# Last down product by feature halves, tile 0's residual and results put in its banks by VectorE, last one-hots made by GpSimd, expert 13's read moved

## What was changed

- The down product of expert 15 has a function of its own, `last_down`: all three passes for features 0 to 511, then all three for features 512 to 1023, with a semaphore for each half. ScalarE reads each half on its own semaphore.
- For tile 0, ScalarE's residual and TensorE's identity product are left out. VectorE adds the two parts of `y_back`, then writes ALPHA times the residual plus that sum into the tile's two banks (`first_residual`), ahead of the last results' remainders.
- The eight one-hot matrices of experts 14 and 15 (128 x 128 each) are made by GpSimd instead of VectorE, once the last gate/up product is done.
- ScalarE reads the result of expert 13 ahead of rounding the down weights of expert 14 instead of behind it. The reads of expert 14's hidden rows (rounded part and remainder) also stand ahead of that rounding, and ahead of VectorE's remainder of those weights.
- TensorE's `open_banks(4, 7)` in the first tile's sum stands behind the last products instead of between.

Left out of the diff below: the semaphores' declarations, the counts of waits in the path for more than 128 rows and in the layer norm, and a renamed register.

```diff
...
@@ -607,25 +608,22 @@
             def first_tile_sum(layer):
 
 
-                pe.wait_ge(s_ax, NT * layer + 1)
+                pe.wait_ge(s_y0, layer + 1)
                 pe.wait_ge(s_lhot, 2 * (layer + 1))
                 pe.wait_ge(s_llo, 4 * layer + 2)
                 for half in range(2):
                     place_rows(0, half, near_hot, (near_hi, near_lo), False)
-                pe.wait_ge(s_y0, layer + 1)
                 for half in range(2):
-                    add_results(0, half)
+                    pe.wait_ge(s_llo, 4 * layer + 3 + half)
+                    place_rows(0, half, last_hot, (last_hi, last_lo), True).then_inc(s_ysum, 1)
                 if layer == 0:
                     pe.wait_ge(s_taps, 1)
                 open_banks(4, 7)
-                pe.wait_ge(s_llo, 4 * (layer + 1))
-                for half in range(2):
-                    place_rows(0, half, last_hot, (last_hi, last_lo), True).then_inc(s_ysum, 1)
 
             def tile_sum(layer, t):
 
 
-                pe.wait_ge(s_ax, NT * layer + t + 1)
+                pe.wait_ge(s_ax, (NT - 1) * layer + t)
                 for half in range(2):
                     place_rows(t, half, near_hot, (near_hi, near_lo), False)
                     if layer == 1 or t < NT - 1:
@@ -915,12 +913,33 @@
                                            ident[:, :])
                     ins.then_inc(s_htr, 1)
 
+                def last_down():
+
+                    hi, lo = w_hi[:, 0, :], w_lo[:, 0, :]
+                    pe.wait_ge(s_ht, E + c0)
+                    pe.wait_ge(s_dhi, E + c0)
+                    pe.wait_ge(s_llo, 4 * layer + 2)
+
+                    def part(half, a, w, first, last):
+                        for k in range(2):
+                            at = slice(k * D + half * CG, k * D + (half + 1) * CG)
+                            ins = pe.matmul(ps[:, 5 + half, :], a[:, k, :], w[:, at], start=first and k == 0,
+                                            stop=last and k == 1)
+                        return ins
+
+                    for half, done in enumerate((s_dn0, s_dn)):
+                        part(half, h_hi, hi, True, False)
+                        if half == 0:
+                            pe.wait_ge(s_dlo, E + c0)
+                        part(half, h_hi, lo, False, False)
+                        if half == 0:
+                            pe.wait_ge(s_hlo, E + c0)
+                        part(half, h_lo, hi, False, True).then_inc(done, 1)
+
                 def down(e, j, turn, left):
                     pe.wait_ge(s_ht, e + (c0 + 1))
                     pe.wait_ge(s_dhi, e + (c0 + 1))
-                    if e == E - 1:
-                        pe.wait_ge(s_llo, 4 * layer + 2)
-                    elif e >= 1:
+                    if e >= 1:
                         pe.wait_ge(s_ye, e + (E - 2) * layer)
 
                     def part(a, w, first, last):
@@ -931,7 +950,7 @@
                                                 stop=last and k == 1)
                         return ins
 
-                    hi, lo = (dn_hi, dn_lo) if left > 1 else (w_hi[:, 0, :], w_lo[:, 0, :])
+                    hi, lo = dn_hi, dn_lo
                     part(h_hi, hi, True, False)
                     pe.wait_ge(s_hlo, e + (c0 + 1))
                     part(h_lo, hi, False, False)
@@ -945,7 +964,8 @@
 
                 def step(e, j, turn, left):
                     if left == 1:
-                        open_banks(0, 1, 2).then_inc(s_open, 1)
+                        open_banks(0, 1).then_inc(s_open, 1)
+                        open_banks(2)
                     hidden_T(e, j)
                     if left == 1:
                         open_banks(3).then_inc(s_open, 1)
@@ -957,7 +977,10 @@
                         tokens_T(e + 2, (j + 2) % 4)
                     if left > 1:
                         gate_up(e + 1, (j + 1) % 4, (0, 1) if left > 2 else (0,))
-                    down(e, j, turn, left)
+                    if left == 1:
+                        last_down()
+                    else:
+                        down(e, j, turn, left)
                     if left == 2:
                         gate_up(e + 1, (j + 1) % 4, (1,))
 
...
@@ -1263,11 +1287,10 @@
                 return act.activation(ps[:, 2 * t:2 * t + 2, :], x_back[:, t, :].rearrange("p (b n) -> p b n", b=2),
                                       ACT.Copy, scale=ALPHA)
 
-            def first_residuals(layer):
+            def second_residual(layer):
                 act.wait_ge(s_xb, 16 * (layer + 1))
-                for t in range(2):
-                    act.wait_ge(s_open, 3 * layer + t + 1)
-                    residual_in_bank(t).then_inc(s_ax, 1)
+                act.wait_ge(s_open, 3 * layer + 2)
+                residual_in_bank(1).then_inc(s_ax, 1)
 
             def last_residuals(layer):
                 act.wait_ge(s_open, 3 * layer + 3)
@@ -1323,8 +1346,11 @@
                                        scale=gate_slot[:, E - 2:E - 1]).then_inc(s_lhi, 1)
 
                 def last_result_hi():
-                    act.wait_ge(s_dn, E - 1 + (c0 + 1))
                     for half in range(2):
+                        if half == 0:
+                            act.wait_ge(s_dn0, layer + 1)
+                        else:
+                            act.wait_ge(s_dn, E + c0)
                         act.activation(last_hi[:, 2 * half:2 * half + 2, :],
                                        ps[:, 5 + half, :].rearrange("p (c n) -> p c n", c=2), ACT.Copy,
                                        scale=gate_slot[:, E - 1:E]).then_inc(s_lhi, 1)
@@ -1333,7 +1359,8 @@
                     unit_hi(e * 2 + (SPLIT0[layer] + kh), 3 * j + kh, raw_count(1 + 2 * layer, 3 * j + kh, turn), kh)
 
                 def step(e, j, turn, left):
-                    hidden_read(e, j)
+                    if left != 2:
+                        hidden_read(e, j)
                     if left > 2:
                         gathered_hi(e + 2, (j + 2) % 4)
                         units(e + 2, (j + 2) % 4, turn + (1 if j >= 2 else 0), 0)
@@ -1344,12 +1371,15 @@
                         silu(e + 1, (j + 1) % 4)
                     if left > 2:
                         units(e + 2, (j + 2) % 4, turn + (1 if j >= 2 else 0), 1)
+                    if left == 3:
+                        result_read(e, j)
+                        hidden_read(e + 1, (j + 1) % 4)
                     if left > 2:
                         down_hi(e + 1, (j + 1) % 4, turn + (1 if j == 3 else 0))
-                    if left > 2:
+                    if left > 3:
                         result_read(e, j)
                     if left == 1:
-                        first_residuals(layer)
+                        second_residual(layer)
                         last_result_hi()
 
                 act.activation(warm[:, layer, 1:2], eps_ln[:, :], ACT.Silu)
...
@@ -1907,9 +1936,8 @@
                                       ).then_inc(s_hlo, 1)
 
                 def step(e, j, left):
-                    if left == 1:
-                        token_rows(last_hot, 1)
-                    hidden_lo(e)
+                    if left != 2:
+                        hidden_lo(e)
                     if left > 2:
                         gathered_lo(e + 2, (j + 2) % 4)
                         units(e + 2, (j + 2) % 4, 0)
@@ -1920,15 +1948,11 @@
                         hidden(e + 1, (j + 1) % 4)
                     if left > 2:
                         units(e + 2, (j + 2) % 4, 1)
+                        if left == 3:
+                            hidden_lo(e + 1)
                         down_lo(e + 1, (j + 1) % 4)
                     if left == 1:
                         last_result()
-
-                def token_rows(hot, n):
-                    for t in range(NT):
-                        ins = dve.tensor_scalar(hot[t], lane_no[:, :], P * t - 1 - NO_ROW, last_token[:, n:n + 1],
-                                                ALU.add, ALU.is_equal)
-                    ins.then_inc(s_lhot, 1)
 
                 def result_lo(n, half, hi, lo):
                     at = slice(2 * half, 2 * half + 2)
@@ -1945,13 +1969,15 @@
 
                 def last_result():
 
-                    token_rows(near_hot, 0)
                     if layer == 0:
                         dve.wait_ge(s_cwt, 1)
                         dve.tensor_copy(taps[:, :, :].rearrange("p w c -> p (w c)"), ps[:, 7, 0:3 * KC]
                                         ).then_inc(s_taps, 1)
                     dve.wait_ge(s_yb[0], 32 * (layer + 1))
-                    add_results().then_inc(s_y0, 1)
+                    do(add_results())
+                    dve.wait_ge(s_xb, 16 * (layer + 1))
+                    dve.wait_ge(s_open, 3 * layer + 1)
+                    first_residual().then_inc(s_y0, 1)
                     for half in range(2):
                         result_lo(1, half, last_hi, last_lo)
 
@@ -1973,6 +1999,11 @@
 
```

(39 more changed lines are left out.)

## The program it belongs to

```python
def _grouped_moe(x, router_w, router_b, w_gu, w_down):
    t = x.reshape(-1, dm)                       # 512 tokens x 1024
    ...
    combine = jnp.sum(jax.nn.one_hot(top_i, N_EXPERTS, dtype=F32) * gates[..., None], axis=1)
    out = jnp.zeros(t.shape, F32)
    for e in range(N_EXPERTS):                  # 16
        gu = t @ w_gu[e]                        # 1024 -> 2 x 256
        h = jax.nn.silu(gu[:, :D_EXPERT]) * gu[:, D_EXPERT:]
        out = out + combine[:, e:e + 1] * (h @ w_down[e]).astype(F32)
    ...

# in _trunk, for each layer:
        ffn = _grouped_moe(x, router_w, router_b, moe_w_gu[i], moe_w_down[i])
        x = _layer_norm(ALPHA * x + ffn, ln2_g[i], ln2_b[i])
```

## The kernel as it stood

| | |
|---|---|
| time, median of 3 runs | 853.91 us (853.86 to 854.09) |
| profiled execution, span | 852.7 us |
| TensorE (PE) busy | 836.8 us, 98% |
| VectorE (DVE) busy | 573.8 us, 67% |
| ScalarE (ACT) busy | 427.0 us, 50% |
| GpSimd (POOL) busy | 147.6 us, 17% |
| chain that ended last, by engine | PE 89%, DVE 8%, ACT 1%, DMA 1% |
| mean granted TensorE clock | 0.998 |

### One profiled run, no edit

The page is one execution under the profiler, slowest core; times in us unless marked ns, Lnnn a source line. Parts: engine busy times, 40 slices in busy tenths (PEclk is TensorE's granted clock), DMA queues, the critical chain, the costliest instruction groups (busy, mean ns, idle before and its releaser), DMA issues.

```text
span 852.7 us, 10034 instructions
## 1 busy us (share of the span) xinstructions
PE 836.8 (98%) x4022; PEld 683.5 (80%) x4022; DVE 573.8 (67%) x731; ACT 427.0 (50%) x430; POOL 147.6 (17%) x132
## 2 busy tenths in 40 slices
PE   9999999999999999999999999999999999999996
PEld 6888888888888668888876988888888578888873
DVE  4532434356766689999997635415666699999987
ACT  4423232343531368888885231121313388888961
POOL 2400000002300113334323300000000222332213
PEclk9999999999999999999999999999999999999999
DMA  9993223111368399999979833230347599999874
GB/s 339 356 374 99 87 63 98 50 50 52 117 226 337 118 353 378 340 353 351 343 264 342 302 99 99 99 98 1 99 159 310 171 392 345 368 354 327 318 263 176
DMA packets 80693, 193.36 MB, mean 227 GB/s; under 512 B 8100, under 2 KB 8288, under 8 KB 80513
## 3 DMA queue, kind: packets, MB, share of 16 engines
q1 hardware_dynamic: 67488, 159.46, 52.0%
q0 software_dynamic: 13152, 33.19, 10.7%
HBM read 178.95 MB, written 29.38 MB: 244 GB/s over the span
## 4 chain that ended last, share of the span: by engine, by line
PE 89%; DVE 8%; ACT 1%; DMA 1%; issue 0%; SPq 0%; DVEq 0%; ACTq 0%
PE ps L516 61%; PE ps L930 10%; PE ps L871 3%; PE ps L697 2%; PE ps L682 2%; PE ps L899 1%; PE ps L579 1%; DVE xt_lo L1901 1%; DVE w_lo L1453 1%; PE ps L786 1%; DVE ps L1488 1%; DVE stats L1478 1%; PE ps L914 1%; PE ps L779 1%; DMA arena<-in_x_sample 1%; DVE arena L1495 1%
## 5 line engine op out<-in xcount | busy, mean ns | idle before, releaser
L1453 DVE TENSOR_TENSOR w_lo<-arena,w_hi 128x2048 fp32r<-128x2048 f32 x99 | 227.2, 2296 | 121.2 <-ACT w_hi L1129 119.8
L1129 ACT ACTIVATE w_hi<-arena 128x2048 fp32r<-128x2048 f32 x100 | 191.5, 1915 | 157.3 <-PE ps L516 149.8
L516 PE MATMUL ps<-w_hi,xt_hi 128*128 128x512 f32 x480 | 192.5, 401 | 0.0
L516 PE MATMUL ps<-w_hi,xt_lo 128*128 128x512 f32 x480 | 187.5, 391 | 0.0
L516 PE MATMUL ps<-w_lo,xt_hi 128*128 128x512 f32 x480 | 187.1, 390 | 0.0
L516 PE MATMUL ps<-xt_hi,w_hi 128*128 128x512 f32 (+1 forms) x304 | 116.5, 383 | 0.0
L516 PE MATMUL ps<-xt_hi,w_lo 128*128 128x512 f32 (+1 forms) x304 | 115.0, 378 | 0.0
L516 PE MATMUL ps<-xt_lo,w_hi 128*128 128x512 f32 (+1 forms) x304 | 114.9, 378 | 0.0
L516 PEld LDWEIGHTS ps<-w_hi,xt_lo 128*128 128x128 f32 x480 | 90.1, 188 | 19.3
L516 PEld LDWEIGHTS ps<-w_lo,xt_hi 128*128 128x128 f32 x480 | 90.3, 188 | 17.7
L516 PEld LDWEIGHTS ps<-w_hi,xt_hi 128*128 128x128 f32 x480 | 90.2, 188 | 17.5
(11 more groups left out here) (256 smaller groups left out, 1102.9 us busy)
## 6 DMA issues: line engine op xcount, KB each, us to landing
arena<-in_moe_w_gu SPq DMA_DIRECT2D x64, 1024.0 KB, 16.5
arena<-in_moe_w_down SPq DMA_DIRECT2D x32, 1024.0 KB, 17.5
arena<-in_mlstm_w_in SPq DMA_DIRECT2D x16, 1024.0 KB, 6.6
arena<-in_conv_w_in SPq DMA_DIRECT2D x12, 1024.0 KB, 10.5
expert_out<-ln_b POOLq DMA_DIRECT2D x8, 1024.0 KB, 13.7
arena<-expert_out SPq DMA_DIRECT2D x16, 512.0 KB, 7.1
arena<-in_mlstm_w_out SPq DMA_DIRECT2D x4, 1024.0 KB, 5.0
x_of_experts<-arena SPq DMA_DIRECT2D x8, 512.0 KB, 10.3
```

Of the source, the lines that this page charges most:

```text
L516: ins = pe.matmul(out, a, b, start=first and n == 0, stop=last and n == 2)
L1129: act.activation(w_hi[:, parity, :], raw(slot), ACT.Copy).then_inc(s_hi, 1)
L1453: dve.tensor_tensor(w_lo[:, parity, :], raw(slot), w_hi[:, parity, :].bitcast(F32), ALU.subtract).then_inc(s_lo, 1)
```

## Forecast, written ahead of the run

A serial chain at each layer's end, not TensorE's throughput, was taken to bound the kernel. Gains of 2.0 us in layer 1 and 1.7 us in layer 0 summed to 3.7 us: 850.3 us, range 849.0 to 852.6.

## Measured

The kernel now needs 0.72% more time.

The changed kernel took 860.48 us (median of 4 runs, 859.25 to 861.38) against 854.0 us before: ratio 1.0072, 95% interval 1.0059 to 1.0084. It is slower by 6.5 us; 3.7 us less were forecast. The span of the profiled execution went from 852.7 to 858.9 us, and TensorE's busy time is the same 836.8 us, though tile 0's identity products are gone from it: products at half the clock make up for them, and the rest of the difference is waiting.

A forecast was written before the change was run, and what follows sets the result against it.

The forecast's parts named there:

- GpSimd's one-hots: At each layer's end, eight on GpSimd cost 2.4 us in proportion to columns, starting near 824.9 us in layer 1.
- the longer figure: About twice 2.4 us for GpSimd's eight one-hot matrices, with a fixed cost in each; it trims some of the gain.
- the way to a slower time: Each one-hot takes 1.2 us on GpSimd, TensorE waits until 834.5, both layers lose 2 us or more: 858 us; slower 0.06.
- The moved read: Layer 0: expert 13's earlier read brings the scatter, and so the results' load, forward by up to 1.8 us.
- VectorE's part: Layer 1's end: about 2.5 us of added work, VectorE free near 827.2, banks filled near 829.8, as the product ends.
- The halves and the left-out products: Layer 1's end: identity products (1.72 us) leave TensorE, first half read about 1.5 us earlier; norm starts 2.0 us sooner.

## Looking back

### Why the prediction was wrong

**Main cause: GpSimd's one-hots ended too late.** The prediction gave eight of them 2.4 us in proportion to columns, or about twice that with a fixed cost, and called the longer figure a trim of the gain. They took 7.94 us in layer 0 and 7.70 us in layer 1: 0.715 us for one of 128 columns, where VectorE needs 0.21 us (eight in 1.65 us), and 1.2 to 1.8 us for those that ran beside VectorE's addition and residual. TensorE waited for them in each layer 2.25 us beyond the filling of tile 0's banks. With this one part put into the old kernel it took 861.72 us, 7.5 us more than before; with this one part taken out of the changed kernel it took 854.91 us, against 854.2 us before. This is the step that failed, and it is the way to a slower time that the prediction had named (1.2 us each, 858 us) and given 6%. Most of the size was within reach: GpSimd's product of two operands of 512 columns takes 1.42 us and its addition of 1024 columns 2.38 us, which leaves about 0.5 us for no columns at all, and eight times that plus the columns is near 5.6 us, an estimate. On the prediction's own clock (start at 824.9 us, banks full at 829.8 us) that ends 0.7 us behind the banks.

**The wait cost more than its length.** The prediction counted a wait as the time waited. The granted clock fell to 0.50 (1.2 GHz) behind TensorE's idle stretch, over 835.0 to 840.4 us in layer 1 and at 0.51 over 458.7 to 462.0 us in layer 0. With products that nobody reads in the wait, the clock stayed at 1.00 and the kernel took 856.64 us instead of 860.48 us, though the placing products began only 0.4 us sooner in each layer. So 3 to 4 of the 6.5 us lost are the clock. The old kernel with only the one-hots moved shows both cases in one execution: in layer 0 TensorE idled 2.29 us, the clock stayed at 1.00, and the convolution's products began 2.5 us later than before, counted from the opening of the banks (TensorE's first product into them); in layer 1 it idled 2.55 us, the clock fell to 0.50, and the last tile's scaling began 4.5 us later. The two layers' ends are not alike, so this pair supports the reading and does not measure it.

**Contention of GpSimd and VectorE was left out.** One one-hot took 0.715 us alone, 1.6 and 1.79 us beside VectorE's addition of 1.23 us, and 2.4 to 2.8 us beside VectorE's splits of 2.29 us; the one of 1.6 us, begun at 830.4 us, ended about 0.6 us behind the addition (831.43 us), which itself was not held up. The Trainium skill, "SBUF — State Buffer", section "Who interferes with whom", says that a VectorE instruction with two SBUF inputs contends with a GpSimd instruction that reads SBUF, and calls the ports that the two share an exclusive lock. The traces agree. In the changed kernel with the other four made ahead of time, four one-hots with no such VectorE operation beside them took 3.10 us in each layer; so eight would take about 6.2 us, an estimate, and the other 1.5 to 1.7 us are contention. Without it, by that estimate, TensorE's 2.25 us of waiting would have been 0.5 to 0.75 us. Against the 2.4 us in proportion to columns the instructions' own length is the larger part of the error; against twice that the two parts are about equal. The change put eight GpSimd instructions next to VectorE's addition, which was there before, and next to the residual, which it had itself moved to VectorE. The Trainium skill, "GPSIMD Engine Reference", section "Engine selection", calls one-input elementwise work on GpSimd roughly line-rate. For instructions as short as these the trace does not bear that out: 0.715 us against VectorE's 0.21 us, with about 0.5 us of it a fixed part by the estimate above.

**The moved read: forecast up to 1.8 us for layer 0's load, measured nothing.** ScalarE's earlier read of expert 13's result was to bring the last scatter to DRAM forward, and with it the load that brings the scattered results back. The scatter's issue did move by about 1.8 us. Its landing did not: issue to load start went from 4.2 to 5.5 us (read in its old place, three kernels, two layers) to 6.3 to 7.1 us (read moved, three kernels). Beside it runs the residual's load of 2 MB, issued 9 to 11 us before the scatter. In these six kernels it lands 13.5 to 15.7 us after its issue, and in both layers the results' load starts 0.2 to 1.4 us behind that landing, wherever the scatter was issued. In the changed kernel with four one-hots made behind the last gather, the residual's load landed later (17.2 and 16.5 us after its issue), the scatter took 8.13 and 7.44 us, and the results' load started 0.25 us ahead of the residual's landing. With these four made during expert 9 the residual's load landed early (8.5 and 10.7 us), and the scatter took 4.15 us in both layers. That the residual's load slows the scatter down fits all of this, but no run took it away, so it stays an inference.

**VectorE's part began late.** The prediction let VectorE start the addition when it was free, 2.4 us behind the opening of the banks. It started 3.65 us (layer 0) and 3.36 us (layer 1) behind it, having waited 1.14 and 0.94 us for the results to land; the banks were full 5.9 us behind the opening in layer 1, where 5.0 us were forecast. The prediction had seen such a wait in layer 0 alone, since in layer 1 VectorE's own one-hots had hidden it.

**The halves and the left-out products did what was said, and it did not pay.** ScalarE reads the first half of expert 15's down product 1.36 us before the second, and the identity products are gone from tile 0. In the changed kernel with four one-hots made during expert 9, which was slow for another reason (862.55 us, gathers held up by these one-hots), the results happened to be early, and there the norm began 2.0 and 1.7 us sooner than before, about as forecast. Without the GpSimd wait, other things bound. With the one-hots on VectorE the norm began only 0.47 and 0.35 us sooner than before; in layer 1 tile 1's sum then waited for its results' load, as GpSimd's addition for it started 8.77 us behind the opening, 6.33 us before (in layer 0 it was 6.58 against 7.01 us, and the gain stayed). The runs of that kernel with a mean granted clock of 0.997 or more took 853.3 to 855.1 us, those with 0.995 or 0.996 took 855.2 to 856.7 us. So the rest of the change is worth nothing that can be measured: 854.91 us with the one-hots on VectorE against 854.2 us before, and 855.06 us with half of them made by GpSimd ahead of time against 854.45 us. How much of that is the load and how much the clock was not separated.

### What to carry to other kernels

- Price small instructions on another engine by rows of that engine, with the fixed part that two sizes of a like operation give away, and ask which of the other engine's instructions will run beside them; columns alone were off by a factor of three here.
- Work that is taken off a busy engine next to a wait leaves that engine idle. On TensorE the products behind the gap can then run at half the clock, as they did here for 3.3 and 5.4 us behind waits of about 3 us, so a wait can cost nearly twice its length (4.5 us for 2.55 us in one layer), and useless products in it can pay.
- When a producer of a transfer is moved forward, follow the transfer to its landing before counting the gain: here it went out 1.8 us earlier and landed no earlier.

### What the runs showed of the hardware

- GpSimd's tensor-scalar instruction of 128 x 128 elements: 0.715 us alone, 1.2 to 1.8 us beside one VectorE operation of 1.23 us on two SBUF operands, 2.4 to 2.8 us beside a VectorE split of 2.29 us. Beside VectorE's work on one SBUF and one PSUM operand it stayed at 0.715 to 0.74 us.
- TensorE's granted clock fell to 0.50 behind idle stretches of 3.13 and 3.38 us in the changed kernel, and in three variants behind others of 2.53, 2.55, 3.09 and 4.06 us. Behind further ones of 1.50, 1.57, 1.96, 2.29 and 2.60 us the products went on at a clock of 1.00. Length alone does not sort them: 2.60 us left the clock up, and 2.53 us did not. The mean clock of the runs with the one-hots on VectorE (0.995 to 0.999) suggests that one kernel has it fall in some executions and not in others; only one execution of each kernel was profiled.
